# State-space stage: input projections two groups ahead, and the C-power table from stacked factors

**Trace summary.** How to read it: one execution, slowest core, us unless ns; L and a number is a source line. 1 busy time by engine, 2 the same in 40 slices (tenths; PEclk the granted TensorE clock), 3 DMA queues, 4 the chain that set the end, 5 groups by cost and what they waited for, 6 DMA issues and landing times.

```text
span 2382.0 us, 27911 instructions; the slowest of 8 cores (2341.7 to 2382.0 us)
## 1 busy us (share of the span) xinstructions
PE 1823.1 (77%) x10000; PEld 864.2 (36%) x10000; DVE 861.5 (36%) x1307; ACT 598.8 (25%) x1003; POOL 535.4 (22%) x487
## 2 busy tenths in 40 slices
PE   1326678878688534767555879999999999899988
PEld 0103334444344312333222334444444444344433
DVE  7316636550365447777721761011011010000013
ACT  1005535552355412233241331000000000000012
POOL 1000012220122207475322431010000000131430
PEclk9667988889799766878776999999999999999989
DMA  9994281220584564776689729556655562736535
GB/s 159 151 149 151 80 102 19 27 19 10 90 110 72 80 81 75 124 122 112 116 146 196 171 93 133 71 76 84 86 73 71 71 88 98 120 57 102 93 54 141
DMA packets 291799, 230.67 MB, mean 97 GB/s; under 512 B 90544, under 2 KB 273328, under 8 KB 287184
## 3 DMA queue, kind: packets, MB, share of 16 engines
q0 software_dynamic: 226544, 146.81, 45.8%
q1 hardware_dynamic: 65120, 82.08, 12.8%
HBM read 345.61 MB, written 23.10 MB: 155 GB/s over the span
## 4 chain that ended last, share of the span: by engine, by line
PE 51%; DVE 14%; DMA 12%; issue 8%; POOL 5%; ACT 4%; SPq 3%; another core or an unknown queue 1%; DVEq 0%; POOLq 0%; ACTq 0%
PE ps L1672 26%; PE ps L1676 12%; DMA hT<-w_mod 5%; PE ps L636 3%; PE ps L1514 2%; PE ps L646 2%; DMA wbig<-w_mod 2%; POOL spare L363 2%; DMA wbig<-w_out 2%; DVE ps L594 2%; POOL mul L887 2%; DVE CAst L1081 2%; DVE ps L595 2%; DVE Pt L583 1%; DVE CAst L1080 1%
## 5 line engine op out<-in xcount | busy, mean ns | idle before, releaser
L1672 PE MATMUL ps<-yT,hT 128*128 128x512 bf16 x2816 | 610.1, 380 | 1.5 <-ACTq L141 1.5
L1672 PEld LDWEIGHTS ps<-yT,hT 128*128 128x128 bf16 x2816 | 276.0, 98 | 335.3 <-issue 4.5
L1676 PE MATMUL ps<-yT,actT 128*128 128x512 bf16 x1248 | 279.7, 386 | 11.3 <-DMA yT<-w_down 11.3
L1625 DVE TENSOR_TENSOR actT<-ps,sg 128x512 bf16<-128x512 f32 x88 | 60.8, 691 | 553.7 <-PE ps L1672 553.7
L1604 ACT ACTIVATE sg<-ps 128x512 f32<-128x512 f32 x88 | 52.5, 597 | 547.7 <-PE ps L1672 547.7
L646 PE MATMUL ps<-hT,wkqs 128*128 128x512 bf16 x768 | 182.2, 393 | 6.8 <-DVE mrow L181 4.5
L1676 PEld LDWEIGHTS ps<-yT,actT 128*128 128x128 bf16 x1248 | 123.0, 99 | 165.8 <-issue 23.0
L363 POOL TENSOR_TENSOR spare<-spare,sinT 128x512 f32<-128x512 f32 x48 | 60.8, 1267 | 482.7 <-ACT spare L408 482.7
L1163 PE MATMUL ps<-hT,wu 128*128 128x512 bf16 x512 | 124.7, 406 | 41.0 <-ACT uT L921 29.1
L709 PE MATMUL ps<-hT 128*128 128x512 bf16 x128 | 44.3, 522 | 127.9 <-DMA hT<-w_mod 127.9
L1347 POOL DMA_DIRECT2D hT<-w_gate x22 | 25.2, 1146 | 468.2 <-PE ps L1672 456.4
(11 more groups left out here) (285 smaller groups left out, 2431.2 us busy)
## 6 DMA issues: line engine op xcount, KB each, us to landing
wbig<-w_mod POOLq DMA_DIRECT2D x16, 2048.0 KB, 19.0
hT<-w_gate POOLq DMA_DIRECT2D x22, 1024.0 KB, 9.5
hT<-w_up POOLq DMA_DIRECT2D x22, 1024.0 KB, 13.7
yT<-w_down POOLq DMA_DIRECT2D x39, 512.0 KB, 11.0
hT<-w_mod POOLq DMA_DIRECT2D x8, 2048.0 KB, 46.8
wkqs<-w_in POOLq DMA_DIRECT2D x16, 512.0 KB, 8.0
yT<-xb SPq DMA_DIRECT2D x8, 1024.0 KB, 6.2
hT<-xb SPq DMA_DIRECT2D x32, 256.0 KB, 6.0
```

The costliest lines, as they stand in the source:

```text
L1625: dve.tensor_tensor(out=actT[:, f, hc * 512:(hc + 1) * 512], in0=ps[4 + n % 4], in1=sg[n % 2][:], op=ALU.mult).then_inc(f_act, 1)
L1672: mm = pe.matmul(ps[bank], lhsT=wt[:, kt, f2 * 128:(f2 + 1) * 128], rhs=h2T[:, kt, tsl], start=(kt == 0), stop=(kt == KT - 1))
L1676: return pe.matmul(ps[tt], lhsT=actT[:, 4 * fb + fi, tt * 128:(tt + 1) * 128], rhs=wdslot(11 * dc + fb)[:, fi, :], start=(fb == 0 and fi = ...
```

**Timings so far.**

| | us |
|---|---|
| device time, median of 3 runs | 2392.22 (2382.57 to 2407.26) |
| profiled execution's own time | 2383.95 |
| its span, slowest core (core 1) | 2382.0 |
| spans of the eight cores | 2341.7 to 2382.0 |
| PE busy | 1823.1 (77%) |
| DVE busy | 861.5 (36%) |
| ACT busy | 598.8 (25%) |
| POOL busy | 535.4 (22%) |
| mean DMA rate | 97 GB/s |

**Computes.**

```python
mod = (jax.nn.silu(c) @ w_mod + b_mod)[:, None, :]
sh1, sc1, gt1, sh2, sc2, gt2 = jnp.split(mod, 6, axis=-1)
h = rmsnorm(x, g_mix) * (1.0 + sc1) + sh1
u, q, k, v = jnp.split(h @ w_in, [1024, 2048, 3072], axis=-1)
y_att = dilated_attention(q, k, v, positions)
# the state-space mixer: 64 groups of 16 channels, 64 complex states each
mag = jnp.exp(a_re * dt)
abar_re, abar_im = mag * jnp.cos(a_im * dt), mag * jnp.sin(a_im * dt)
bu = einsum('bsgc,gpc->bsgp', u, f * b)          # complex
st = associative_scan(st[t] = abar * st[t-1] + bu[t])   # complex, over the 2048 positions
y = real(einsum('bsgp,gcp->bsgc', st, c)) + d_skip * u
vg = jax.nn.gelu(y)
y_ssm = vg * jax.nn.sigmoid(vg @ w_glu + b_glu)
x = x + gt1 * (concat([rmsnorm(y_ssm, g_ssm_out), rmsnorm(y_att, g_attn_out)]) @ w_out)
h = rmsnorm(x, g_ffn) * (1.0 + sc2) + sh2
x = x + gt2 * ((jax.nn.silu(h @ w_gate) * (h @ w_up)) @ w_down)
return rmsnorm(x, g_final)
```

**Change tried.** The two products of each C-table element are now both made on one row: rows 0 to 63 hold the real part and rows 64 to 127 the imaginary one. ScalarE lays the factors out so (`stacked`, ten copies a round), GpSimd makes two products of 128 x 1088 for each of the two parts where there were four of 128 x 544, and VectorE adds them in one operation of 128 x 1088 for each part, where there were four on 64 rows. The input projection runs two rounds ahead instead of one, and `v_in` of the next round comes ahead of its `lags` on TensorE. On VectorE the sums of the B table come ahead of the angle tables. The projection to `uT` is written out at the end of a round and read back in the next one. The modulation product of the next round is ahead of `y_all`, its weights are issued between the parts of the B table and those of the C table, and the loads of `wu` and their waits move with the projection.

```diff
-            AKr = sb("AKr", [128, 32, 17], F32, ph)
-            AKi = sb("AKi", [128, 32, 17], F32, ph)
+            AK = sb("AK", [128, 2, 32, 17], F32, ph)
-            Cn = [sb("Cn%d" % i, [128, 32, 16], F32, ph) for i in range(2)]
+            CC = sb("CC", [128, 2, 32, 16], F32, ph)
+            AKs = sb("AKs", [128, 2, 8, 17], F32, ph)
+            Cs = sb("Cs", [128, 2, 8, 16], F32, ph)
-            mul = [[sb("mul%d_%d" % (i, k), [128, 544], F32, ph) for k in range(4)] for i in range(2)]
+            mulb = [sb("mul%d" % i, [128, 2176], F32, ph) for i in range(2)]
...
+        AKr, AKi = AK[:, 0, :, :], AK[:, 1, :, :]
+        Cn = [CC[:, i, :, :] for i in range(2)]
+        mul = [[mulb[i][:, 544 * k:544 * k + 544] for k in range(4)] for i in range(2)]
...
                     sp.dma_start(out=t[64 * g2:64 * g2 + 64, :, :], in_=pairs_view(src)[g2]).then_inc(m_bc, 16)
 
-            def u_in(ct):
-
+            def u_write(ct):
                 sp.wait_ge(m_uT, 8 * ct + 8)
                 sp.dma_start(out=ud[ct], in_=uT[:].rearrange("p (s x) -> p s x", s=8)).then_inc(m_uw, 16)
+
+            def u_read(ct):
                 sp.wait_ge(m_uw, 16 * (ct + 1))
...
                 for s in range(8):
                     sp.dma_start(out=T01[16 * s:16 * s + 16, :, 16 * s:256], in_=Kb[:, :, 0:256 - 16 * s]).then_inc(m_tp, 16)
-            u_in(0)
-            t_in(0)
+            u_write(0)
+            u_read(0)
+            u_write(1)
             mod_store(sp, 8)
             mod_bias(sp, 10)
             for ct in range(8):
+                t_in(ct)
                 if ct < 7:
-                    u_in(ct + 1)
+                    u_read(ct + 1)
                 sp.wait_ge(m_gelu, ct + 1)
                 for s in range(8):
                     sp.dma_start(out=vgd[ct].rearrange("g c s x -> s c g x")[s], in_=vgsh[16 * s:16 * s + 16, :, :]).then_inc(m_vw, 16)
                 if ct < 7:
-                    t_in(ct + 1)
                     mod_store(sp, 9 + ct)
                 if ct < 5:
                     mod_bias(sp, 11 + ct)
+                if ct < 6:
+                    u_write(ct + 2)
 
...
             pool.memset(T01[:], 0.0).then_inc(m_pool, 1)
             pool.memset(mgt, 0.0).then_inc(m_pool, 1)
+            for ct in range(2):
+                pool.wait_ge(m_proj, 4 * (ct + 1))
+                load(ct + 2)
             pool.wait_ge(m_setup, 1)
...
                 if blk >= 2:
                     pool.wait_ge(m_add, blk - 1)
-                m = mul[blk % 2]
-                i0 = 4 * ct + 2 * (part % 2)
                 if part < 2:
-                    nk, (ar, ai), (xr, xi) = 16, AKrev, Bn
-                    outs = [m[k][:, 0:512] for k in range(4)]
+                    m = mul[blk % 2]
+                    i0 = 4 * ct + 2 * part
+                    a = [t[:, i0:i0 + 2, 0:16].unsqueeze(3).to_broadcast([128, 2, 16, 16]) for t in AKrev]
+                    x = [t[:, i0:i0 + 2, :].unsqueeze(2).to_broadcast([128, 2, 16, 16]) for t in Bn]
+                    for k, (u, v) in enumerate(((0, 0), (1, 1), (0, 1), (1, 0))):
+                        pool.tensor_tensor(out=m[k][:, 0:512].rearrange("p (i k c) -> p i k c", i=2, c=16), in0=a[u], in1=x[v], op=ALU.mult).then_inc(m_mul, 1)
                 else:
-                    nk, (ar, ai), (xr, xi) = 17, (AKr, AKi), Cn
-                    outs = [m[k] for k in range(4)]
-                a = [t[:, i0:i0 + 2, 0:nk].unsqueeze(3).to_broadcast([128, 2, nk, 16]) for t in (ar, ai)]
-                x = [t[:, i0:i0 + 2, :].unsqueeze(2).to_broadcast([128, 2, nk, 16]) for t in (xr, xi)]
-                for k, (u, v) in enumerate(((0, 0), (1, 1), (0, 1), (1, 0))):
-                    pool.tensor_tensor(out=outs[k].rearrange("p (i k c) -> p i k c", i=2, c=16), in0=a[u], in1=x[v], op=ALU.mult).then_inc(m_mul, 1)
+                    pool.wait_ge(m_px, 10 * (ct + 1))
+                    gs = slice(4 * (part - 2), 4 * (part - 2) + 4)
+                    for k in range(2):
+                        pool.tensor_tensor(out=mulb[blk % 2][:, 1088 * k:1088 * k + 1088].rearrange("p (g k c) -> p g k c", g=4, c=16),
+                                           in0=AKs[:, k, gs, :].unsqueeze(3).to_broadcast([128, 4, 17, 16]),
+                                           in1=Cs[:, k, gs, :].unsqueeze(2).to_broadcast([128, 4, 17, 16]), op=ALU.mult).then_inc(m_mul, 1)
             for ct in range(8):
-                for part in range(4):
-                    products(ct, part)
-                if ct < 6:
-                    pool.wait_ge(m_proj, 4 * (ct + 1))
-                    load(ct + 2)
+                products(ct, 0)
+                products(ct, 1)
                 if ct < 7:
                     mod_load(pool, 9 + ct)
+                products(ct, 2)
+                products(ct, 3)
+                if 1 <= ct < 5:
+                    pool.wait_ge(m_proj, 4 * (ct + 2))
+                    load(ct + 3)
 
...
                     act.wait_ge(m_vw, 128 * ct)
                 act.activation(out=vgsh[:].rearrange("p g x -> p (g x)"), in_=psall[:, 3072:4096], func=AF.Gelu).then_inc(m_gelu, 1)
+
+            def stacked(ct):
+
+                if ct == 0:
+                    act.wait_ge(m_setup, 1)
+                else:
+                    act.wait_ge(m_mul, 12 * ct)
+                isl = slice(4 * ct, 4 * ct + 4)
+                for g2 in range(2):
+                    rows = slice(64 * g2, 64 * g2 + 64)
+                    for half in range(2):
+                        act.activation(out=AKs[64 * half:64 * half + 64, :, g2::2, :], in_=AK[rows, :, isl, :], func=AF.Copy).then_inc(m_px, 1)
+                    act.activation(out=Cs[0:64, :, g2::2, :], in_=CC[rows, :, isl, :], func=AF.Copy).then_inc(m_px, 1)
+                    act.activation(out=Cs[64:128, 0, g2::2, :], in_=CC[rows, 1, isl, :], func=AF.Copy).then_inc(m_px, 1)
+                    act.activation(out=Cs[64:128, 1, g2::2, :], in_=CC[rows, 0, isl, :], func=AF.Copy, scale=-1.0).then_inc(m_px, 1)
             u_out(0, range(4))
+            u_out(1, range(4))
+            stacked(0)
             turned(0)
             g_out(0)
             k_out(0)
             for ct in range(8):
                 if ct < 7:
-                    u_out(ct + 1, range(3))
+                    stacked(ct + 1)
+                if ct < 6:
+                    u_out(ct + 2, range(2))
                 y_out(ct)
+                if ct < 6:
+                    u_out(ct + 2, range(2, 3))
                 if ct < 7:
-                    u_out(ct + 1, range(3, 4))
+                    g_out(ct + 1)
+                    turned(ct + 1)
+                if ct < 6:
+                    u_out(ct + 2, range(3, 4))
                 if ct < 7:
-                    turned(ct + 1)
-                    g_out(ct + 1)
                     k_out(ct + 1)
...
-            dve.tensor_tensor(out=Cn[1][:], in0=q[2], in1=q[3], op=ALU.add).then_inc(m_setup, 1)
+            dve.scalar_tensor_tensor(out=Cn[1], in0=q[2], scalar=-1.0, in1=q[3], op0=ALU.mult, op1=ALU.subtract).then_inc(m_setup, 1)
...
             def sums(ct, part):
                 blk = 4 * ct + part
-                dve.wait_ge(m_mul, 4 * (blk + 1))
+                dve.wait_ge(m_mul, 12 * ct + (4, 8, 10, 12)[part])
                 m = mul[blk % 2]
...
                     if ct > 0:
                         dve.wait_ge(m_y, ct)
-                    for g2 in range(2):
-                        rows = slice(64 * g2, 64 * g2 + 64)
-                        v = [m[k][rows, :].rearrange("p (i x) -> p i x", i=2) for k in range(4)]
-                        gsl_ = slice(4 * (part - 2) + g2, 4 * (part - 2) + 4, 2)
-                        c.then(dve.tensor_tensor(out=CAst[0:64, gsl_, :], in0=v[0], in1=v[1], op=ALU.subtract))
-                        ins = dve.scalar_tensor_tensor(out=CAst[64:128, gsl_, :], in0=v[2], scalar=-1.0, in1=v[3], op0=ALU.mult, op1=ALU.subtract)
-                        if g2 == 0:
-                            c.then(ins)
-                        else:
-                            ins.then_inc(m_add, 1)
+                    a, b = (mulb[blk % 2][:, 1088 * k:1088 * k + 1088].rearrange("p (g x) -> p g x", g=4) for k in range(2))
+                    dve.tensor_tensor(out=CAst[:, 4 * (part - 2):4 * (part - 2) + 4, :], in0=a, in1=b, op=ALU.add).then_inc(m_add, 1)
 
...
                     else:
                         ins.then_inc(m_X, 1)
+            mod_row(dve, 8, 0)
             tables(0)
             for part in range(4):
                 sums(0, part)
-            mod_row(dve, 8, 0)
             lag0(0)
             for ct in range(8):
                 scan(ct)
                 if ct < 7:
+                    sums(ct + 1, 0)
+                    sums(ct + 1, 1)
                     tables(ct + 1)
-                    for part in range(4):
-                        sums(ct + 1, part)
                     mod_row(dve, 9 + ct, 0)
+                    sums(ct + 1, 2)
```

(34 more changed lines are left out.)

**Effect.** Slower: a run takes 0.86% more time than it did.

| | before | after |
|---|---|---|
| median of the runs side by side, us | 2381.27 | 2399.81 |
| ratio to before, 95% interval | | 1.0086, 1.0064 to 1.0108 |
| profiled execution's own time | 2383.95 | 2399.63 |
| its span, slowest core | 2382.0 (core 1) | 2398.1 (core 4) |
| end of the attention's last matmul (L703) to the first scan | 921.5 - 825.2 = 96.3 | 916.4 - 816.5 = 99.9 |

What follows compares the result with a forecast made beforehand. A closed VectorE chain was taken to bound each 36.5 us round; three loops would make it about 29. Seven rounds save 52 us, the first round's CAst 5 more: 2392 - 57 = 2335 us, range 2308 to 2366.

Steps and rivals of the forecast that it cites:

- The step that failed: TensorE's order in a round: y_all, half of the projection, g_turn, v_in and the lags, put at 15 us behind T01.
- the three loops of 26 to 27 us: VectorE's chain 26 us, T01 transfer plus TensorE's order 27 us, DMA work 26 us; together a round of about 29 us.
- The bound of before: State-space stage before the change: rounds of 36.5 us, no engine full, bounded by a closed chain on VectorE.
- One term of it: End of VectorE's chain: lags, lag0 and v_in before the next scan, put at 3 us.
- The C-table sums: CAst sums on VectorE: eight 64-row operations become two on 128 rows at 2.5 us each, 12 us become 5.
- The angle tables: Angle tables on VectorE in each round, put at 3.7 us in the new chain.
- The 3.3 us: VectorE's idle in a round, to go because earlier GAb sums give GpSimd its buffers back earlier.
- The scan and the B-table sums: First terms of the new VectorE chain: scan and state 9.7 us, GAb sums 3.5 us.
- The start of the stage: First round of the state-space stage: the shorter CAst was to save some 5 us more.
- The other side: Late w_mod load in a fuller DMA stretches rounds to 38 us, about 2400 us; slower by over 1%: chance 0.02.
- The floor by DMA: DMA work in a round of the state-space stage: 26 us whatever the order.
- VectorE's chain, put at 26 us: New VectorE chain of a round, summed as 9.7+3.5+3.7+0.7+5+3 = 26 us.

**Why the prediction was wrong.**

A gain of 57 us was forecast, for 2335 us; the kernel became 0.86% slower, 2399.81 against 2381.27 us, outside the range of 2308 to 2366 us.

**The main cause.** TensorE's third projection piece of a round writes the PSUM bank in which the modulation row was made, and so waits until VectorE has read that row. The new order puts that reading behind the B-table sums and the angle tables, after the scan. TensorE stands still there for 12 us in each of the six rounds that have a projection, 72.6 us in all, and the transposes of the B table, the last projection piece, v_in (the chunk inputs that the scan needs) and through it the next scan stand behind it in order: a round takes 41 us instead of 36.5. With that one VectorE operation moved to right after the scan, and all else of the change kept, the rounds took 31 us and the kernel 2340.92 us, 59 us less than the changed kernel and 1.5% less than before (ratio 0.9847, 0.9824 to 0.987). With it moved further back, behind the C-table sums, the kernel took 2412.51 us.

**The step that failed** is the TensorE order that was added up as "y_all, half of the projection, g_turn, v_in and the lags in order, 15 us". In the changed kernel this stretch took 28 us, from y_all's start at 1010.9 until the lags were done and the next scan began at 1039.2 (g_turn are the transposes of the B table). Of these, 12 us are the wait inside it, which was not in the sum, and 2.3 the slower third piece behind it. The diff shows the wait: ahead of the third piece (`tc == 2`) there is now one for `g_ev`, `8 + ct`, with `mod_row(dve, 9 + ct, 0)` behind `tables(ct + 1)`. A loop from VectorE to TensorE and back, scan to row to third piece to v_in to scan, was not among the three loops of 26 to 27 us that were to make a round of 29. It measures 26.3 + 11.3 + 3.6 = 41.2 us.

**The bound of before** was read rightly: a closed chain over VectorE with 12 us of C-table sums in each 36.5 us round. One term of it was read too small: from the start of the lags to the next scan it was 4.8 us (1065.08 to 1069.91), not 3. In the new order, with the row moved, this stretch took 3.7 us.

**The C-table sums** were to fall from 12 to 5 us; in the changed kernel the two operations took 2.47 us in all. That fall is larger than forecast, and it gained nothing there, because TensorE was still at the pieces ahead of the lags when they ended. With the table alone in the old order the kernel took 2370.1 us, 0.9968 of before: the sums did get shorter, but Dd, the small product of 16 x 128 for `d_skip` behind them, took 6.71 us beside GpSimd's next products. With Dd made right after the scan the kernel took 2356.36 us, 0.9919 of before.

**The angle tables** were priced at 3.7 us, their length of before. They then ran while GpSimd waited for buffers. In the new order GpSimd works through its C products at that time, and they ran from 1014.81 to 1023.26, 8.5 us. The 3.3 us for which VectorE had waited for GpSimd's products did go, as forecast, but more than that was paid for on VectorE, on the path that leads to the row. The scan and the B-table sums had been priced at 9.7 and 3.5 us; they took 12.5 and 4.3, also beside GpSimd's products. From the scan until the row was read VectorE so took 26.2 us, where the prediction's terms give 17.6. Putting the tables back ahead of the sums, with the row still behind both, gave 2368.23 us, 0.998 of before (0.9925 to 1.0035), and TensorE's wait fell from 60.6 to 33.5 us for five rounds. So the loss against before needs both the place of the row and the slow tables ahead of it, while the larger part of what the order can give comes from the row. Once the row stood right after the scan, undisturbed tables gained nothing: 2359.03 us against 2340.92, because GpSimd's products began later and the sums then waited for them.

**The clock** added to the wait, which the forecast left out. While TensorE stood still its granted clock was 0.50, the lower of its two levels (1.2 GHz), and the third piece after it ran at 0.61 on average and took 5.90 us; the fourth, at 1.00 (2.4 GHz), took 3.62. With the row moved the third piece had 1.00. The Trainium skill, on the page "TensorE: Matmul & The Clock Gate", in the section "What's actually happening", says that activity releases a throttled default state; the trace agrees (0.50 in the idle stretch, 1.00 in the fourth piece, behind the work of the third).

**The start of the stage** was to gain 5 us and lost about 6: from the end of the attention to the first scan it took 95.1 to 96.5 us on the eight cores before, and 99.9 to 102.2 in the changed kernel. With the table alone in the old order it took 87.6 to 90.2, so the forecast gain was there, and the new order cost more than it gave. The trace of the changed kernel shows two waits there. GpSimd now issues the weights of the fourth projection only when all pieces of the second are done, and makes its first product behind that issue; VectorE has the modulation row ahead of its first tables, and the product of that row stands behind the second projection on TensorE:

```profile
888.01 1.14 POOL L868 DMA_DIRECT2D wu<-w_in  x1 [12.64 <-PE ps L1195]
...
891.18 0.68 DVE L181 TENSOR_TENSOR mrow<-ps,mrow 1x512 f32<-1x512 f32 x1 [13.53 <-PE ps L173]
```

In the kernel before GpSimd's first product, at 888.94, began as soon as its inputs were made (888.79). In the changed one they were made at 877.65, and it began at 889.17. Neither wait was taken out by itself, and moving the row of the later rounds left the start at 99.0 to 102.0 us.

**The other side** was priced at about 2400 us, through a late load of `w_mod`. The time came out there, 2399.81 us, by luck and not by that way: the load was in time (its product was done at 1007.6, 16 us before its row was read), and the reading of the row was what came late, by VectorE's order. The time itself, 0.86% slower, lies where the forecast had put a chance of 6%, within 1% of before.

**The floor by DMA**, 26 us a round, was not what held the changed kernel (DMA share 0.67 in a round of 41.5 us). In the kernel with the row moved the share was 0.91 in 30.9 us, which is 28 us of transfers. A round of it took 31 us where 29 were forecast, but for another reason than the three loops: VectorE's chain, put at 26 us, took the whole round, with 9.9 us of tables instead of 3.7, and no wait of TensorE for a transfer shows in these rounds. So even with the row moved the kernel gained about 36 us by the ratio, and not 57.

**What to carry to other kernels.**

When work is put in a new order, list every wait of every engine in the new order beside the place at which its releaser now stands in its own engine's order; a wait that cost nothing before can close a loop. A small operation that frees a shared PSUM bank (a part of the memory into which TensorE writes) belongs ahead of long work on its engine; here its place alone decided between 1.5% faster and 0.9% slower. Work that is moved next to GpSimd's operations is to be priced at its held length, and what was beside them before is to be looked at as well.

**What the runs showed of the hardware.**

While GpSimd worked, most VectorE operations with both inputs in SBUF (the on-chip memory), or tensor_scalar operations on float32 in SBUF, took about as long as one GpSimd operation. Three of the angle tables' five operations went from 0.69 and 0.43 us to 2.51, 2.33 and 2.07 us beside GpSimd products of 128 x 1088, 2.33 us each (9.33 / 4). At the start of the stage in the kernel before, beside GpSimd products of 128 x 512, 1.33 us each (10.60 / 8), the same operations took 1.09 and 1.35 us: a wider GpSimd operation holds VectorE longer. The Trainium skill, on the page "SBUF — State Buffer", in the section "Who interferes with whom", calls the pair of ports that the two share an exclusive lock held for the whole instruction, and counts both kinds of operation among those that can contend. The trace agrees for these.

Not expected was a VectorE operation held far longer than one GpSimd instruction. In the old order with the new table, the product Dd (16 x 128, 0.28 us where GpSimd stood still) took 6.71 us beside products of 8.17 / 8 = 1.02 us each, so about six of them passed ahead of it. In the kernel before it took 0.42 us at the median, also behind the C sums and beside B products (1065.37, in products from 1061.21 to 1070.75). A sum in the scan of the changed kernel (128 x 512, 0.68 us before) took 2.42 us at 1000.43, beside products of 8.59 / 8 = 1.07 us. What decides whether a waiting VectorE operation gets in between two GpSimd operations is left open.
